# Multiplying tokens before they are divided by their rms, in two feed-forwards of a two-block transformer

## The chip, the cores and the metric

The kernel runs on one core of one Trainium2 chip. The metric is the device time of the whole kernel in microseconds (us). TensorE (PE in the profile) multiplies matrices, VectorE (DVE), ScalarE (ACT) and GpSimd (POOL) work on elements, and SyncE (SP) issues the DMAs. Each engine works through its own instructions in order and waits on semaphores that others raise.

## The reference

The reference is a stack of two transformer blocks of two layers each, for 256 latent tokens (with 256 context tokens beside them in most of the first block) of width 1024. The change concerns the feed-forwards of the second block and the last one of the first block. In the second block each layer is

```python
x = x + 0.5 * swiglu_2(rms_norm_2(x, ffn1_norm[l]), ffn1_w_gu[l], ffn1_w_down[l])
x = x + hybrid_mixer(rms_norm_2(x, mix_norm[l]), ...)
x = x + 0.5 * swiglu_2(rms_norm_2(x, ffn2_norm[l]), ffn2_w_gu[l], ffn2_w_down[l])
```

with

```python
def rms_norm_2(x, g, eps=NORM_EPS):
    y = xf * lax.rsqrt(jnp.mean(xf * xf, axis=-1, keepdims=True) + eps)
    return (y * g.astype(jnp.float32)).astype(x.dtype)

def swiglu_2(x, w_gu, w_down):
    g, u = jnp.split(x @ w_gu, 2, axis=-1)
    return (jax.nn.silu(g) * u) @ w_down
```

The hidden width is 2816. Feed-forward ffn2 of one layer is followed directly by ffn1 of the next; that happens twice among the feed-forwards of 256 tokens: from the first block's last ffn2 to layer 0's ffn1 of the second block, and from layer 0's ffn2 to layer 1's ffn1. The last feed-forward of the first block also has a shift, a scale and a gate from a condition.

## The kernel before

Tokens are kept transposed: `k.x` holds 8 chunks (KD) of 128 features by tokens. All weights stream through a ring of four slots (RING = 4) as "units" of a plan; unit u+4 is fetched by SyncE into its slot when TensorE has raised `unit_done` for unit u. Every float32 product is made of three passes over two parts: a high part (a rounded copy, made by ScalarE, `split_high`, L511) and a low part (the rest, made by VectorE, `split_low`, L519). The pairs of weight parts are four deep in these feed-forwards (`depth = 4`), so that the parts of unit u+4 are made while unit u is being finished. `product_of_parts` (L533) issues the three matmuls.

A feed-forward (`half_ffn`) runs through four stretches of units: 11 input units (hidden chunks 0 to 10), 8 output units, 11 input units, 8 output units. An input unit has gate and up tile of one hidden chunk, 2 x 8 chunks x 3 passes = 48 matmuls of 128 x 256; an output unit gives one chunk of x, 11 x 3 = 33 matmuls. After an input unit ScalarE applies silu (L725), VectorE multiplies by the up tile (L819), ScalarE copies the high part (L727) and VectorE takes the low part (L821). After an output unit VectorE adds the product to x (L836). In the last stretch ScalarE also squares each new chunk (L391) and GpSimd adds the squares of chunks 0 to 6 (L406).

Then `invert_rms` sums over features with matmuls by ones (L433), takes the root on ScalarE (L445), the reciprocal on VectorE (L450), and spreads the inverse rms over all partitions with matmuls (L438) into a PSUM bank, `k.spread`. Here the block of instructions ends, where all engines meet, and the next one starts (L690). The next feed-forward first makes its `normed` parts, chunk by chunk: VectorE scales x by gain and spread (L794), ScalarE copies the high part (L711), VectorE takes the low part (L806), and TensorE's first unit goes chunk by chunk behind them. The first two units' weight parts are made ahead, in the last stretch of the feed-forward before (`ahead=2`).

Of the kernel before, what the change touches and what calls it, by code (L numbers as in the profile page):

```python
# [13 lines left out]
P = 128  # L14
# [398 lines left out]

def invert_rms(k, block, tokens, last, bank=None):

# [240 lines left out]

def half_ffn(k, tokens, name, layer, gain, shift, gate, stream=None, ahead=0, between=lambda engine: None, spread=None):

# [5 lines left out]
    ready, pairs = k.ahead[specs[0].name], RING if stream is None else STREAM_PAIRS  # L664
    t = {n: k.tally("ffn_" + n) for n in ("scaled", "shifted", "normed", "silu_done", "gated", "hidden_high")}
    if ahead:
# [21 lines left out]

    ffn_buffers(k, tokens, depth)
    with nc.Block() as block:  # L690
        total_units = k.plan[-1].start + k.plan[-1].n
# [12 lines left out]
        def _(act):  # L704
            for q in range(ready, 1):
                split(split_high, act, 0, q)
            for c in range(KD):
# [11 lines left out]
            for s, spec in enumerate(specs):  # L719
                def unit_in(i, c, spec=spec, half=s // 2):  # L720
# [3 lines left out]
                    act.wait_ge(k.banks_free, i * RING + (spec.start + c + RING - 1))  # L724
                    nc.scalar.activation(row[:, T], k.psum[:, bank(spec, c), T], ACT.Silu).then_inc(t["silu_done"].sem, 1)  # L725
                    act.wait_ge(t["gated"].sem, i * RING + (t["gated"].base + n))
# [19 lines left out]
        def _(pe):  # L746

            for s, spec in enumerate(specs):
# [27 lines left out]
                if s == 0:  # L776
                    unit_in(0, 0, first_unit=True)
                    each_unit(pe, 1, 3, unit_in, looped(s))
                    each_unit(pe, 3, spec.n, unit_in, looped(s))
                elif s % 2 == 0:  # L780
                    each_unit(pe, 0, spec.n, unit_in, looped(s))
                else:
                    each_unit(pe, 0, spec.n, unit_out, looped(s))

        @block.vector
        def _(dve):
# [10 lines left out]

            scale(0)
            for c in range(KD):
                if c + 1 < KD:  # L800
# [9 lines left out]
                last.then_inc(t["normed"].sem, 1)  # L810
            for q in range(max(ready, 1), depth):
                split(split_low, dve, 0, q)
            between(dve)
            for s, spec in enumerate(specs):
                def unit_in(i, c, spec=spec, half=s // 2):
                    wait_product(k, dve, spec, i, c)
                    row, n = k.rows[(half * KH + c) % 2][:, T], half * KH + c + 1
                    dve.wait_ge(t["silu_done"].sem, i * RING + (t["silu_done"].base + n))
                    nc.vector.tensor_tensor(row, row, k.psum[:, bank(spec, c) + 1, T], ALU.mult).then_inc(t["gated"].sem, 1)  # L819
# [9 lines left out]
                def unit_out(i, c, spec=spec, s=s):  # L829
# [3 lines left out]
                    chunk = i * RING + c  # L833
                    for cond, part in (halves(tokens) if callable(gate) else [(0, T)]):
                        row = one(k.x, chunk, col=part)
                        last = nc.vector.scalar_tensor_tensor(row, k.psum[:, bank(spec, c), part],  # L836
                                                              gate(chunk, cond) if callable(gate) else gate, row,
                                                              ALU.mult, ALU.add)
                    last.then_inc(k.banks_free, 1)
                    if s < len(specs) - 1:  # L840
                        split(split_low, dve, i, at(spec, c) + depth)
                    elif c >= late:
                        split(split_low, dve, 0, at(spec, c) + depth - late)
                    if stream is not None:
# [6 lines left out]

        invert_rms(k, block, tokens, first + total - 1, spread)
    if stream is not None:
        stream.close()
    for name, n in dict(scaled=KD, shifted=KD, normed=KD, silu_done=KF, gated=KF, hidden_high=KF).items():
        t[name].close(n)
# [2286 lines left out]

def merge_branches(k, l, block):

# [5 lines left out]
         [k.y[:, c, :] for c in (6, 7)]]  # L3151
    first, ahead = spec.start, 1
    k.ahead[after.name] = ahead
# [31 lines left out]
    def _(act):  # L3185
# [19 lines left out]
        for c in range(out.n):  # L3205
            wait_product(k, act, out, 0, c)
            if c + 2 < out.n:
                split_high(k, act, 0, out.start + c + 2)
            elif c + 2 - out.n < ahead:
                split_high(k, act, 0, after.start + c + 2 - out.n)  # L3210
            act.wait_ge(k.banks_free, out.start + c + 1 + RING)
            for tt in range(2):
                square_chunk(k, act, LAT, c * 2 + tt)

    @block.vector
    def _(dve):
# [24 lines left out]
        for c in range(out.n):  # L3241
            if c + 2 < out.n:
                split_low(k, dve, 0, out.start + c + 2)
            elif c + 2 - out.n < ahead:
                split_low(k, dve, 0, after.start + c + 2 - out.n)
# [4 lines left out]
            last.then_inc(k.banks_free, 1)  # L3250

    sum_squares(k, block, LAT)
    invert_rms(k, block, LAT, out.start + out.n - 1)
    for name in names:
        t[name].close(KD)


def hybrid_mixer(k, l, gain):

# [35 lines left out]
    with k.nc.Block() as block:  # L3295
# [9 lines left out]
        gates_and_attention(k, l, block)  # L3305
        merge_branches(k, l, block)
    k.forget_ready.close(2), k.selector_landed.close(32)


def second_block(k, w):  # L3310
    k.cos2, k.sin2 = k.r_stage[:, 0, :], k.r_stage[:, 1, :]
    k.selector = w["selector"].rearrange("j (h t) -> j h t", h=4)
    for l in (0, 1):
        for m in ("ffn1", "mix", "ffn2"):
            at_gain = k.vec_at[f"{m}_b{l}"]
            gain = lambda c, cond, at_gain=at_gain: column(k.vec, at_gain + c)
            if m == "mix":
                hybrid_mixer(k, l, gain)
            else:
                half_ffn(k, LAT, m, f"_b{l}", gain, None, 0.5, ahead=2 if m == "ffn1" or l == 0 else 0)  # L3320

# [11 lines left out]
def program(nc, w, out):  # L3333
    rows, vec_at = vector_rows()
    _, const_at = constant_table()
    with ExitStack() as ctx:
# [55 lines left out]
        for l in (0, 1):  # L3392
# [6 lines left out]
            else:  # L3399
# [3 lines left out]
            parts = [sb(f"mixed_part{n}", [P, KD, tokens], F32R) for n in range(2)]  # L3403
            add_product_of_parts(k, k.spec(f"out{l}"), tokens, k.mix, parts, mix_gate(k), bank=7 if l == 0 else None)
            half_ffn(k, tokens, "ffn2", l, *modulated(k, 2), half_gate(k, 1), streams[1] if l == 0 else None, ahead=(1, 2)[l],
                     between=(lambda engine: None, rope_tables(k, w))[l])
        second_block(k, w)
        head_buffers(k)
# [19 lines left out]
```

## Time and profile before

| | |
|---|---|
| median of 3 runs | 3415.0 us (3414.61 to 3420.14) |
| profiled execution | 3425.85 us, its span 3424.1 us |
| mean granted TensorE clock | 0.969 |
| TensorE matmul busy | 3239.0 us, 95% of the span |
| VectorE, ScalarE, GpSimd busy | 1977.5 us (58%), 1420.1 us (41%), 193.0 us (6%) |
| DMA | 478.27 MB, mean 140 GB/s |

Times in the rows below are us from the span's start; the granted clock is given as a share of 2.4 GHz, so 0.5 is 1.2 GHz. The busy share is an average over all stages; what a change in one stage is worth is read from that stage's own rows. Some of the matmul records are missing from the trace, so that counts of them can fall a few per cent short.

### The profile page before, as it was taken

How to read it: one execution, taken by the hardware profiler on the slowest of the kernel's cores; microseconds unless marked ns; L12 is line 12 of the kernel's file. 1: busy time of each engine (PE TensorE's matmuls, PEld its weight loads, DVE VectorE, ACT ScalarE, POOL GpSimd, SP SyncE). 2: the span in 40 equal slices, each digit the busy share in tenths (PEclk: the TensorE clock that was granted, in tenths of full speed). 3: DMA queues.
4: the chain of work that ended last, by engine and by line, in shares of the span. 5: the costliest groups of instructions: out<-in, count | busy, mean ns of one | idle time of the engine just before them, and what ended most of it. 6: DMA issues, size and time to landing. Idle time of an engine off the chain costs nothing. (4 is left out here: it accounts for less than half of the span.)

```text
span 3424.1 us, 51000 instructions
## 1 busy us (share of the span) xinstructions
PE 3239.0 (95%) x20294; PEld 2878.2 (84%) x20294; DVE 1977.5 (58%) x2541; ACT 1420.1 (41%) x2342; POOL 193.0 (6%) x151
## 2 busy tenths in 40 slices
PE   5999999889999999999889999999999999999999
PEld 4878777468787788877579999899999999999898
DVE  4776759747777633344445555555455555655654
ACT  3333334643333322234344444355444444464443
POOL 1000011000000100020000100300000102100000
PEclk7999999989999999999999999999999999999999
DMA  7566632026666323332136656553556565544564
GB/s 221 157 181 181 168 94 78 13 68 180 176 192 179 104 83 108 87 92 89 47 100 181 176 154 183 158 161 100 151 149 186 166 183 153 171 125 114 166 182 130
DMA packets 769419, 478.27 MB, mean 140 GB/s; under 512 B 37973, under 2 KB 746164, under 8 KB 769092
## 3 DMA queue, kind: packets, MB, share of 16 engines
q1 hardware_dynamic: 767200, 474.88, 48.9%
q8 instruction: 137, 2.24, 0.3%
q10 hardware_dynamic: 2020, 0.64, 0.1%
q14 instruction: 62, 0.51, 0.1%
HBM read 474.40 MB, written 1.05 MB: 139 GB/s over the span
## 5 line engine op out<-in xcount | busy, mean ns | idle before, releaser
L533 PE MATMUL psum<-normed,weights_part 128*128 128x256 f32 (+1 forms) x11616 | 1829.6, 319 | 39.3 <-DVE normed L808 11.6
L533 PEld LDWEIGHTS psum<-normed,weights_part 128*128 128x128 f32 x11616 | 1657.4, 193 | 196.1 <-issue 42.1
L519 DVE TENSOR_TENSOR weights_part<-weights,weights_part 128x2048 fp32r<-128x2048 f32 (+1 forms) x413 | 885.7, 2147 | 614.7 <-ACT weights_part L511 614.4
L511 ACT ACTIVATE weights_part<-weights 128x2048 fp32r<-128x2048 f32 (+1 forms) x413 | 738.5, 1791 | 655.9 <-PE psum L533 417.3
L533 PE MATMUL psum<-hidden,weights_part 128*128 128x256 f32 (+1 forms) x4224 | 680.9, 323 | 0.4 <-DVE hidden L821 0.4
L533 PEld LDWEIGHTS psum<-hidden,weights_part 128*128 128x128 f32 x4224 | 614.5, 190 | 62.1 <-DVE hidden L821 0.8
L1003 DVE SCALAR_TENSOR_TENSOR stage<-weights,cond,stage 128x768 f32<-128x768 f32 x294 | 281.0, 1018 | 0.0
L406 POOL TENSOR_TENSOR square<-square,rinvs 128x256 f32<-128x256 f32 (+1 forms) x39 | 65.1, 1669 | 2797.0 <-ACT rinvs L391 2795.4
L725 ACT ACTIVATE rinvs<-psum 128x256 f32<-128x256 f32 (+1 forms) x88 | 39.8, 452 | 212.3 <-PE psum L533 212.3
L533 PE MATMUL psum<-weights_part,normed 128*128 128x256 f32 x960 | 119.1, 285 | 0.0
L533 PEld LDWEIGHTS psum<-weights_part,normed 128*128 128x128 f32 x960 | 116.3, 192 | 2.6 <-issue 2.5
L727 ACT ACTIVATE hidden<-rinvs 128x256 f32 (+3 forms) x88 | 43.9, 499 | 176.9 <-DVE rinvs L819 176.9
L727 ACT ACTIVATE hidden<-roots 128x256 f32 (+3 forms) x88 | 43.9, 499 | 172.7 <-DVE roots L819 172.7
L836 DVE SCALAR_TENSOR_TENSOR x<-psum,gate,x 128x256 f32<-128x256 f32 (+1 forms) x112 | 49.5, 478 | 112.9 <-PE psum L533 112.9
L725 ACT ACTIVATE roots<-psum 128x256 f32<-128x256 f32 (+1 forms) x88 | 40.0, 454 | 177.6 <-PE psum L533 177.3
L819 DVE TENSOR_TENSOR rinvs<-rinvs,psum 128x256 f32<-128x256 f32 (+1 forms) x88 | 45.4, 516 | 99.0 <-ACT rinvs L725 99.0
L1774 DVE SCALAR_TENSOR_TENSOR mix<-ypad,vec,mix 128x512 f32<-128x512 f32 x120 | 88.6, 774 | 1.1
L819 DVE TENSOR_TENSOR roots<-roots,psum 128x256 f32<-128x256 f32 (+1 forms) x88 | 45.3, 514 | 63.5 <-ACT roots L725 63.5
L821 DVE TENSOR_TENSOR hidden<-rinvs,hidden 128x256 f32 (+3 forms) x88 | 46.3, 526 | 60.8 <-ACT hidden L727 60.8
L821 DVE TENSOR_TENSOR hidden<-roots,hidden 128x256 f32 (+3 forms) x88 | 46.3, 526 | 60.8 <-ACT hidden L727 60.8
L533 PE MATMUL psum<-mixed_part,weights_part 128*128 128x512 f32 (+1 forms) x384 | 68.7, 342 | 4.7 <-DVE mixed_part L620 4.7
L533 PEld LDWEIGHTS psum<-mixed_part,weights_part 128*128 128x128 f32 x384 | 60.2, 193 | 13.5 <-issue 5.6
(441 smaller groups left out, 2445.0 us busy)
## 6 DMA issues: line engine op xcount, KB each, us to landing
weights<-in_l_ffn_w_in SPq DMA_DIRECT2D x176, 512.0 KB, 5.1
weights<-in_ffn_w_gu SPq DMA_DIRECT2D x176, 512.0 KB, 5.0
weights<-in_l_mod_w SPq DMA_DIRECT2D x168, 384.0 KB, 3.3
weights<-in_w_in SPq DMA_DIRECT2D x34, 1024.0 KB, 5.2
weights<-in_w_gate SPq DMA_DIRECT2D x64, 512.0 KB, 5.4
weights<-in_l_ffn_w_out SPq DMA_DIRECT2D x64, 384.0 KB, 4.1
weights<-in_ffn_w_down SPq DMA_DIRECT2D x64, 384.0 KB, 3.9
weights<-in_l_ffn_w_out SPq DMA_DIRECT2D x64, 320.0 KB, 3.3
```

Source lines behind the costliest of these rows:

```text
L406: k.nc.gpsimd.tensor_tensor(total, total, buffers[n % 2], ALU.add).then_inc(summed.sem, 1)
L511: k.nc.scalar.activation(k.parts[part][0][:, W], k.slots[slot][:, W], ACT.Copy).then_inc(k.high_done, 1)
L519: k.nc.vector.tensor_tensor(k.parts[part][1][:, W], k.slots[slot][:, W], k.parts[part][0][:, W].bitcast(F32), ALU.subtract).then_inc(k.spl ...
L533: mm = k.nc.tensor.matmul(to, left[a], right[b], start=first and n == 0, stop=last and n == len(PASSES) - 1)
L725: nc.scalar.activation(row[:, T], k.psum[:, bank(spec, c), T], ACT.Silu).then_inc(t["silu_done"].sem, 1)
L727: nc.scalar.activation(one(k.hidden[0], i * RING + c, col=T), row[:, T], ACT.Copy)\
L819: nc.vector.tensor_tensor(row, row, k.psum[:, bank(spec, c) + 1, T], ALU.mult).then_inc(t["gated"].sem, 1)
L821: nc.vector.tensor_tensor(one(k.hidden[1], i * RING + c, col=T), row, one(k.hidden[0], i * RING + c, col=T).bitcast(F32), ALU.subtract)\
L836: last = nc.vector.scalar_tensor_tensor(row, k.psum[:, bank(spec, c), part], gate(chunk, cond) if callable(gate) else gate, row, ALU.mult, ...
L1003: ins = k.nc.vector.scalar_tensor_tensor(total, self.buffer(n), scale, total, ALU.mult, ALU.add)
L1774: last = nc.vector.scalar_tensor_tensor(total, of, weight, total, ALU.mult, ALU.add)
```

## The change

Two feed-forwards, ffn1 of layers 0 and 1 of the second block, start without waiting for the inverse rms. Since the rms is one number per token, (x · gain / rms) @ W = ((x · gain) @ W) / rms.

- In the last stretch of the feed-forward before (`following`), ScalarE makes the high part of x · gain and VectorE the low part of each chunk as it is finished, into the place of `normed`.
- TensorE multiplies chunks 0 to 6 of the next unit 0 ahead of the sums of squares (`begin`), and chunk 7 between these sums and the spread (`finish`).
- The block that follows copies the spread into SBUF (`rms_copied`). In its input units VectorE multiplies the gate tile by the inverse rms before silu (`gate_scaled`); the up tile isn't scaled. In its output units VectorE multiplies the product by 0.5 and the inverse rms (`out_scaled`) and then adds it to x, with another instruction, where one did both.
- In all feed-forwards four deep, the low half of weights is made one unit later (`depth - late`, in all stretches and not in the last alone).
- `merge_branches` and `hybrid_mixer` get a `following` too, which is always None here, so nothing changes in what they issue.

```diff
@@ invert_rms(k, block, tokens, last, bank=None, following=None)
     @block.tensor
     def _(pe):
+        if following is not None:
+            following.begin(pe)
         pe.wait_ge(summed.sem, chunks_summed)
         pe.wait_ge(k.banks_free, RING + last)
...
         mm.then_inc(t["added"].sem, 1)
+        if following is not None:
+            following.finish(pe)
         pe.wait_ge(t["inverse"].sem, t["inverse"].base + 1)
...
+class Unscaled:
...
+    def high(self, act, c):
+        self.k.nc.scalar.activation(self.parts[0][:, c, :], self.k.x[:, c, 0:LAT], ACT.Copy, scale=self.gain(c, 0))\
+            .then_inc(self.highs.sem, 1)
+
+    def low(self, dve, c):
+        dve.wait_ge(self.highs.sem, self.highs.base + c + 1)
+        self.k.nc.vector.scalar_tensor_tensor(self.parts[1][:, c, :], self.k.x[:, c, 0:LAT], self.gain(c, 0),
+                                              self.parts[0][:, c, :].bitcast(F32), ALU.mult, ALU.subtract).then_inc(self.lows.sem, 1)
+
+    def chunks(self, pe, some):
+        for tile in range(2):
+            for kc in some:
+                if tile == 0:
+                    pe.wait_ge(self.lows.sem, self.lows.base + kc + 1)
+                mm = product_of_parts(self.k, self.k.psum[:, 2 * (self.spec.start % RING) + tile, 0:LAT],
+                                      [pair_tiles(w)[:, tile, kc] for w in self.weights], [x[:, kc, :] for x in self.parts],
+                                      kc == 0, kc == KD - 1)
+        return mm
+
+    def begin(self, pe):
+        _, self.weights = wait_parts(self.k, pe, 0, self.spec.start)
+        self.chunks(pe, range(KD - self.late))
+
+    def finish(self, pe):
+        self.chunks(pe, range(KD - self.late, KD)).then_inc(self.k.unit_done, 1)
...
@@ half_ffn, ScalarE
+                    if unscaled is not None:
+                        act.wait_ge(t["gate_scaled"].sem, i * RING + (t["gate_scaled"].base + n))
+                    nc.scalar.activation(row[:, T], k.psum[:, bank(spec, c), T] if unscaled is None else row[:, T], ACT.Silu)\
+                        .then_inc(t["silu_done"].sem, 1)
...
                     if last:
                         act.wait_ge(k.banks_free, spec.start + c + 1 + RING)
+                        if following is not None:
+                            following.high(act, c)
                         square_chunk(k, act, tokens, c)
@@ half_ffn, TensorE
-                    unit_in(0, 0, first_unit=True)
+                    if unscaled is None:
+                        unit_in(0, 0, first_unit=True)
                     each_unit(pe, 1, 3, unit_in, looped(s))
+                    if unscaled is not None:
+                        pe.wait_ge(t["rms_copied"].sem, t["rms_copied"].base + 1)
                     each_unit(pe, 3, spec.n, unit_in, looped(s))
@@ half_ffn, VectorE
+            if unscaled is None:
+                scale(0)
+            else:
+                nc.vector.tensor_copy(rms, k.spread).then_inc(t["rms_copied"].sem, 1)
+                dve.wait_ge(t["rms_copied"].sem, t["rms_copied"].base + 1)
...
-            for q in range(max(ready, 1), depth):
+            for q in range(max(ready, 1), depth - late):
                 split(split_low, dve, 0, q)
...
+                    if unscaled is not None:
+                        nc.vector.tensor_tensor(row, k.psum[:, bank(spec, c), T], rms, ALU.mult).then_inc(t["gate_scaled"].sem, 1)
...
-                    split(split_low, dve, i, at(spec, c) + depth)
+                    split(split_low, dve, i, at(spec, c) + depth - late)
...
+                    if unscaled is not None:
+                        row, total, n = one(k.x, chunk, col=T), sums[c % 2], (s // 2) * KD + c + 1
+                        dve.wait_ge(k.banks_free, i * RING + (spec.start + c + RING - 1))
+                        nc.vector.scalar_tensor_tensor(total, k.psum[:, bank(spec, c), T], gate, rms, ALU.mult, ALU.mult)\
+                            .then_inc(t["out_scaled"].sem, 1)
+                        if not last_spec:
+                            split(split_low, dve, i, at(spec, c) + depth - late)
+                        elif following is not None and c > 0:
+                            following.low(dve, c - 1)
+                        dve.wait_ge(t["out_scaled"].sem, i * RING + (t["out_scaled"].base + n))
+                        nc.vector.tensor_tensor(row, row, total, ALU.add).then_inc(k.banks_free, 1)
+                        if last_spec:
+                            split(split_low, dve, i, at(spec, c) + depth - late)
+                    else:
...
+                        if following is not None and last_spec and c > 0:
+                            following.low(dve, c - 1)
+                        split(split_low, dve, i, at(spec, c) + depth - late)
+                    if last_spec and following is not None and c == KD - 1:
+                        dve.wait_ge(k.banks_free, spec.start + c + 1 + RING)
+                        following.low(dve, c)
```

`following` is made by `unscaled_start(k, "ffn1", 0, 1)` in the first block's last feed-forward and by `unscaled_start(k, "ffn1", 1, 1)` in layer 0's ffn2, with `late = 1` chunk for `finish`; the block that follows gets it as `unscaled`.

## Rows read from the trace of the kernel before

**Rows 1.** Windows: length, busy us of each engine, clock, DMA share, GB/s.

```profile
1958.50:1975.70 17.20, 11.18 (x63) 10.79 (x63) 10.67 (x20) 7.59 (x14) 3.25 (x2) 0.70 0.29 79
...
2687.00:2704.00 17.00, 10.34 (x62) 9.99 (x63) 9.74 (x20) 7.19 (x15) 3.25 (x2) 0.70 0.29 79
2704.00:2889.00 185.00, 184.60 (x1537) 184.19 (x1535) 100.09 (x97) 85.86 (x92) 8.15 (x4) 1.00 0.63 181
```

**Rows 2.** Timeline, second transition: start, us, instructions, idle before.

```profile
2655.15 31.84 PE L533 MATMUL psum<-hidden,weights_part 128*128 128x256 f32 x264
...
2683.11 2.29 DVE L519 TENSOR_TENSOR weights_part<-weights,weights_part 128x2048 fp32r<-128x2048 f32 x1 [3.58 <-ACT weights_part L511]
...
2685.50 1.92 ACT L511 ACTIVATE weights_part<-weights 128x2048 fp32r<-128x2048 f32 x1 [2.12 <-DMA weights<-in_ffn_w_gu]
...
2687.80 2.53 POOL L406 TENSOR_TENSOR square<-square,rinvs 128x256 f32<-128x256 f32 x1 [1.80 <-ACT rinvs L391]
2689.66 0.42 DVE L836 SCALAR_TENSOR_TENSOR x<-psum,x 128x256 f32<-128x256 f32 x1
...
2690.47 0.72 POOL L406 TENSOR_TENSOR square<-square 128x256 f32<-128x256 f32 x1
...
2692.12 0.99 PE L433 MATMUL psum<-consts,rinvs 128*128 128x1 f32 x4
...
2693.67 1.22 PE L438 MATMUL psum<-consts,rms 128*128 128x128 f32 x4 [0.55 <-DVE rms L450]
2695.22 0.48 DVE L794 SCALAR_TENSOR_TENSOR roots<-x,vec,psum 128x256 f32<-128x256 f32 x1 [1.61 <-PEq L690]
...
2696.76 3.44 PE L533 MATMUL psum<-normed,weights_part 128*128 128x256 f32 x16 [1.87 <-DVE normed L806]
...
2704.05 6.75 SPq L333 DMA_DIRECT2D weights<-in_ffn_w_gu  x4
```

**Rows 3.** Timeline, first transition.

```profile
1929.82 28.72 PE L533 MATMUL psum<-hidden,weights_part 128*128 128x256 f32 x238
...
1956.42 1.92 ACT L511 ACTIVATE weights_part<-weights 128x2048 fp32r<-128x2048 f32 x1 [1.85 <-DMA weights<-in_ffn_w_gu]
...
1975.76 6.75 SPq L333 DMA_DIRECT2D weights<-in_ffn_w_gu  x4
```

**Rows 4.** Timeline, end of layer 1's ffn1, before the mixer.

```profile
2891.62 0.42 ACT L391 ACTIVATE rinvs<-x 128x256 f32<-128x256 f32 x1 [2.39 <-POOL square L406]
...
2892.44 0.61 PE L433 MATMUL psum<-consts,square 128*128 128x1 f32 x4 [3.45 <-POOL square L406]
...
2892.91 0.58 PE L433 MATMUL psum<-consts,rinvs 128*128 128x1 f32 x4
...
2894.05 1.07 PE L438 MATMUL psum<-consts,rms 128*128 128x128 f32 x4 [0.55 <-DVE rms L450]
```

**Rows 5.** Timeline of PE at two other gaps.

```profile
600.41 1.86 PE L1483 MATMUL psum<-consts,head_rows 128*96 128x128 f32 x8 [2.11 <-ACT head_keys L1633]
...
1731.91 6.35 PE L533 MATMUL psum<-mixed_part,weights_part 128*128 128x256 f32 x51 [2.12 <-DVE mixed_part L620]
```

**Rows 6.** Windows of PE behind these two gaps: length, busy us, clock, DMA.

```profile
600.00:604.00 4.00, 3.59 (x11) 0.57 0.00 0
1731.00:1735.00 4.00, 3.09 (x26) 1.00 0.02 6
```

**Rows 7.** Timeline, an input unit of layer 1's ffn1.

```profile
2711.98 0.36 ACT L725 ACTIVATE rinvs<-psum 128x256 f32<-128x256 f32 x1
...
2714.32 0.41 DVE L819 TENSOR_TENSOR rinvs<-rinvs,psum 128x256 f32<-128x256 f32 x1
2714.87 0.42 ACT L727 ACTIVATE hidden<-rinvs 128x256 f32 x1 [2.52 <-DVE rinvs L819]
```

**Rows 8.** Waits inside layer 1's ffn1, 2704 to 2889: us, times, longest.

```profile
PE psum L533 <- DVE hidden L821: 0.4, 1, 0.4
```

More of the change, by code:

```diff
@@ L654, in ffn_buffers, with __init__, close, half_ffn @@
     k.rows = [k.roots[:, 1, 0:tokens], k.rinvs[:, 1, 0:tokens]]
-def half_ffn(k, tokens, name, layer, gain, shift, gate, stream=None, ahead=0, between=lambda engine: None, spread=None):
+class Unscaled:
+    def __init__(self, k, spec, gain, late):
+        self.k, self.spec, self.gain, self.late = k, spec, gain, late
+        sb = region(k, PARTS_4)
+        self.parts = [sb(f"unscaled{n}", [P, KD, LAT], F32R) for n in range(2)]
+        self.highs, self.lows = k.tally("unscaled_high"), k.tally("unscaled_low")
+    def high(self, act, c):
[19 more added lines that the diff above has]
+        self.chunks(pe, range(KD - self.late, KD)).then_inc(self.k.unit_done, 1)
+    def close(self):
+        self.highs.close(KD), self.lows.close(KD)
+def half_ffn(k, tokens, name, layer, gain, shift, gate, stream=None, ahead=0, between=lambda engine: None, spread=None,
+             unscaled=None, following=None):
     nc, T = k.nc, slice(0, tokens)
@@ L689, in half_ffn @@
     ffn_buffers(k, tokens, depth)
+    if unscaled is not None:
+        k.normed = unscaled.parts
     with nc.Block() as block:
@@ L706, in _ @@
                 split(split_high, act, 0, q)
-            for c in range(KD):
+            for c in range(KD if unscaled is None else 0):
                 act.wait_ge(t["scaled"].sem, t["scaled"].base + c + 1)
@@ L833, in unit_out @@
                     chunk = i * RING + c
[L834 to L843, printed above, removed]
+                    last_spec = s == len(specs) - 1
+                    if unscaled is not None:
+                        row, total, n = one(k.x, chunk, col=T), sums[c % 2], (s // 2) * KD + c + 1
[11 more added lines that the diff above has]
+                    else:
+                        for cond, part in (halves(tokens) if callable(gate) else [(0, T)]):
+                            row = one(k.x, chunk, col=part)
+                            last = nc.vector.scalar_tensor_tensor(row, k.psum[:, bank(spec, c), part],
+                                                                  gate(chunk, cond) if callable(gate) else gate, row,
+                                                                  ALU.mult, ALU.add)
+                        last.then_inc(k.banks_free, 1)
+                        if following is not None and last_spec and c > 0:
+                            following.low(dve, c - 1)
+                        split(split_low, dve, i, at(spec, c) + depth - late)
@@ L850, in _ @@
                 stream.derive(dve)
-        invert_rms(k, block, tokens, first + total - 1, spread)
+        invert_rms(k, block, tokens, first + total - 1, spread, following)
+    if following is not None:
+        following.close()
     if stream is not None:
         stream.close()
-    for name, n in dict(scaled=KD, shifted=KD, normed=KD, silu_done=KF, gated=KF, hidden_high=KF).items():
+    normed_here = KD if unscaled is None else 0
+    for name, n in dict(scaled=normed_here, shifted=normed_here, normed=normed_here, silu_done=KF, gated=KF, hidden_high=KF,
+                        rms_copied=int(unscaled is not None), gate_scaled=KF if unscaled is not None else 0,
+                        out_scaled=2 * KD if unscaled is not None else 0).items():
         t[name].close(n)
@@ L3151, in merge_branches @@
          [k.y[:, c, :] for c in (6, 7)]]
-    first, ahead = spec.start, 1
+    first, ahead = spec.start, 1 if following is None else 2
     k.ahead[after.name] = ahead
@@ L3208, in _ @@
                 split_high(k, act, 0, out.start + c + 2)
-            elif c + 2 - out.n < ahead:
-                split_high(k, act, 0, after.start + c + 2 - out.n)
+            elif c + 2 == out.n:
+                split_high(k, act, 0, after.start)
             act.wait_ge(k.banks_free, out.start + c + 1 + RING)
+            if following is not None:
+                following.high(act, 2 * c), following.high(act, 2 * c + 1)
             for tt in range(2):
                 square_chunk(k, act, LAT, c * 2 + tt)
+        if ahead > 1:
+            split_high(k, act, 0, after.start + 1)
     @block.vector
@@ L3243, in _ @@
                 split_low(k, dve, 0, out.start + c + 2)
-            elif c + 2 - out.n < ahead:
-                split_low(k, dve, 0, after.start + c + 2 - out.n)
+            elif c + 2 == out.n:
+                split_low(k, dve, 0, after.start)
             slot = wait_product(k, dve, out, 0, c)
@@ L3250, in _, with hybrid_mixer @@
             last.then_inc(k.banks_free, 1)
+            if following is not None:
+                if c:
+                    following.low(dve, 2 * c - 2), following.low(dve, 2 * c - 1)
+                if c == out.n - 1:
+                    dve.wait_ge(k.banks_free, out.start + out.n + RING)
+                    following.low(dve, 2 * c), following.low(dve, 2 * c + 1)
+        if ahead > 1:
+            split_low(k, dve, 0, after.start + 1)
     sum_squares(k, block, LAT)
-    invert_rms(k, block, LAT, out.start + out.n - 1)
+    invert_rms(k, block, LAT, out.start + out.n - 1, None, following)
+    if following is not None:
+        following.close()
     for name in names:
         t[name].close(KD)
-def hybrid_mixer(k, l, gain):
+def hybrid_mixer(k, l, gain, following):
     sb = region(k, PARTS_2)
@@ L3313, in second_block @@
     for l in (0, 1):
[L3314 to L3320, printed above, removed]
+        half_ffn(k, LAT, "ffn1", f"_b{l}", gain_of(k, "ffn1", l), None, 0.5, ahead=2, unscaled=unscaled)
+        unscaled = None
+        hybrid_mixer(k, l, gain_of(k, "mix", l), unscaled)
+        following = unscaled_start(k, "ffn1", 1, 1) if l == 0 else None
+        half_ffn(k, LAT, "ffn2", f"_b{l}", gain_of(k, "ffn2", l), None, 0.5, ahead=2 if l == 0 else 0, unscaled=unscaled,
+                 following=following)
+        unscaled = following
 def head_buffers(k):
```

25 lines of the change are left out of this document (15 added, 10 removed).

## The prediction

> **What bounds the kernel now.** I read the busy shares on the page first, then windows, then the timeline of the two places that the change touches. The windows show where TensorE's idle time lies: inside a feed-forward of the second block it is busy for 184.6 of 185.0 us, at full clock, with VectorE busy for about 100 us and ScalarE for about 86 us; in the 17 us between the last output unit and the end of the next feed-forward's first unit it is busy for some 11 of 17.2 us and 10 of 17.0 us, at a mean clock of 0.70 [rows 1]. So a change inside the units is worth nothing while its engines stay under TensorE, and all that can be won lies in those two gaps. Full-clock price of a unit: 264 matmuls took 31.84 us, 0.1206 us each [rows 2]; an input unit has 48, 5.79 us, an output unit 33, 3.98 us.
>
> **The gap in detail** (layer 0's ffn2 to layer 1's ffn1; the other is alike). TensorE ends the last output product at 2686.99. x of chunk 7 comes only at 2689.66, as VectorE is in the low half of weights split behind a DMA. GpSimd's add of squares takes 2.53 us beside that low half and 0.72 us alone, so the last sum ends at 2691.19. Then sums of the squares, root, reciprocal, spread (to 2694.89), then scaling, and the first matmul of unit 0 at 2696.76, at half clock; the DMA that waits for the end of unit 0 is issued at 2704.05 [rows 2]. The first gap: product ends 1958.54, the DMA goes out at 1975.76 [rows 3]. From the end of the output to the end of unit 0 that is 17.0 and 17.2 us.
>
> **Part 1: the transitions.** Removed from the path: per transition 8 scalings on VectorE (0.48 us), 8 copies on ScalarE and 8 low halves, of which the wait for the first was on TensorE's path. Added: per chunk one ScalarE copy with the gain and one VectorE low half, in the last output section; TensorE goes from the output straight into chunks 0 to 6 of unit 0. I rerun the timeline of the gap at 2687 with them, ScalarE ops at 0.42 us [rows 7], low halves at 0.48 us, the scaling of the same form [rows 2].
> ScalarE: the split of unit 1's weights waits for its DMA until 2685.50 and ends at 2687.42 [rows 2]; then high(5) to 2687.8, a square, high(6) to 2688.4.
> VectorE: the low half of unit 0's weights first waits for low(4), so ends at 2686.14 instead of 2685.40, 0.85 us before TensorE wants it. x(6), then low(5) waits for high(5), to 2688.3; unit 1's low half to 2690.5; x(7) to 2690.85; low(6) to 2691.25; high(7), low(7) to 2691.85.
> TensorE: chunks 0 to 5 take 18 matmuls, 2.17 us, to 2689.2. It stands until low(6), 2.0 us, to 2691.25. 3 + 21 matmuls, 2.9 us: 2694.15. The 8 small matmuls of the sums, 1.1 us by the rows at full clock [rows 4]: 2695.25. Chunk 7, 6 matmuls, 0.72 us, covers root and reciprocal, which took 0.56 us between sums and spread [rows 2]: 2695.97. The spread, 1.07 us [rows 4]: 2697.0. All engines meet at the end of a block: the first VectorE instruction came 0.33 us after the spread [rows 2]; I take that for TensorE: unit 1 starts at 2697.35, against 2704.0. Gain 6.65 us.
> In the first gap weights landed earlier beside TensorE (split of unit 1 at 1956.42 [rows 3]), low(6) ends at 1962.2, and TensorE stands for 1.5 us. The same sum gives unit 1 at 1968.3, against 1975.7: 7.4 us. Together 14.05 us.
> GpSimd's last sum, held up by low(6) and low(7), would end by about 2693.1, one us before TensorE asks for it: hidden. If that cover were gone it would cost what it is late.
>
> **Part 2: the clock.** Those sums hold at full clock. In this trace the clock falls to 0.5 after some gaps and not after others of the same length: a 2.11 us gap before 600.41 is followed by a mean of 0.57 over 4 us, a 2.12 us gap before 1731.91 by 1.00 [rows 5, 6]. The short dips cost 0.43 x 4 = 1.7 us each. Bounds per transition: 0, and three times that, 5.1 us (17.2 us at 0.70, what the transition loses now [rows 1]). With stands of 1.5 and 2.0 us and the small matmuls behind them I take one short dip in the two transitions: -1.7 us.
>
> **Part 3: inside the two unscaled feed-forwards.** VectorE gets one gate multiply per input unit (0.41 us, the price of the multiply beside it, [rows 7]), one add per output unit (0.42), one copy of the rms. VectorE has 85 us to spare in 185 [rows 1]; 22 x 0.41 + 16 x 0.42 = 15.7 us fit. What counts is the relay after a product: gate 0.41, silu 0.36, multiply 0.41, copy 0.42 [rows 7], low 0.42 as x's update, then the low half of weights 2.29 [rows 2]: 4.3 us, some 4.8 with handovers, under 5.79. It is safe since low halves are moved one unit later (in all four-deep feed-forwards): VectorE then takes weights whose high half ScalarE did a unit ago, instead of waiting for ScalarE's 1.92 us [rows 2]. Weights are ready two to three units ahead, so the move costs TensorE nothing. At the turn from input to output units, the last hidden chunk was needed 30 matmuls, 3.6 us, after its product and waited for only 0.4 us in all [rows 8]; gate, silu, multiply, copy and low end about 2.4 us after the product when VectorE is not blocked. Bounds: gain 0.4, loss 0.5 us a feed-forward; I take 0. At the start, unit 2's low half is ready some 4.25 us after the block begins, while TensorE has unit 1 until 5.79: hidden, 1.5 us of cover.
>
> **Part 4: the way from these feed-forwards to the mixer.** x(7) comes one VectorE op later (0.45 us), but its square waited for GpSimd till 2891.62 and is only needed for the second half of the sums at 2892.91 [rows 4]: it slips to about 2892.3, hidden. What may not be hidden is GpSimd's sum, on which TensorE waits: the new add reads two SBUF operands, as the low half does, beside which the sum took 2.53 instead of 0.72 us [rows 2]. Bounds 0 and 0.8 us each (the add's 0.42, and x(6) pushing the low half by about 0.3); I take 0.4, -0.8 us for two.
> The Trainium skill (GPSIMD Engine Reference, section Specifications: "Shared with VectorE (contention with DVE instructions in a 2-port perf mode or with two SBUF inputs)") says the same of the add, and the trace's 2.53 against 0.72 agrees. By it the loss here would be the add's own time, 0.42 each, and without it none.
>
> **Sum.** 14.05 - 1.7 - 0.8 = 11.55 us. The profiled execution took 3425.85 us (its span 3424.1), 0.3% above the median of the runs, 3415.0. 3425.85 - 11.5 = 3414.3; carried to the median, 3403.5 us, -0.34%. A change under about 0.2%, 7 us, can't be told from none.
>
> **Rivals.**
> A. The forecast, 0.62: gain 9.5 to 13, 3402 to 3405.5.
> B. The clock stays full through both transitions, 0.14: 14.05 - 0.8, and a stand shorter than computed; gain 13 to 15.5, 3399.5 to 3402. For it: no gap above 2.0 us. Against: after the 2.11 us gap it fell [rows 5, 6].
> C. The clock falls as long as now in both, or the stand for low(6) is longer as low halves queue behind ScalarE, 0.12: 14.05 - 0.8 - 2 x 3.4 to 5.1, so 3 to 7 us, 3408 to 3412. For it: sums and spread leave TensorE almost empty for 2.5 us after the stand. Against: 24 full matmuls between.
> D. It doesn't do what it says, 0.07: the chain from the last x to the spread is untouched, so if low(6) came only with GpSimd's last sum at about 2693, TensorE would stand 1.8 us longer in each transition and the clock would fall as now: 14.05 - 0.8 - 3.6 - 10.2, about nothing; 3412 to 3416. For it: low(6) stands behind three VectorE instructions and a DMA. Against: none of these is longer than in the timeline.
> E. Slower, 0.05: the relay becomes the pace. If the low half had still to wait for the same unit's high half, the relay is 4.3 + 1.92 = 6.2 us against 5.79: 0.43 x 44 units = 19 us, net +7, 3422. It decides from 5.79 + 14/44 = 6.1 us a unit. Against: the order in the diff takes the 1.92 us off, and VectorE's busy share is 54%.
>
> **Numbers.** Likeliest 3403.5 us. Range 3399 to 3410.5, which holds A and B and the better half of C. Faster by over 0.2% (under 3408.2): A and B and a part of C, 0.82. Within 0.2%: the rest of C and D, 0.13. Slower: E, 0.05.
>
> **What the profile after will show.** TensorE's gap before the sums gone, split into a stand of 1.5 to 2 us on low(6) and next to nothing before unit 1; unit 1 starting 9.8 and 10.4 us after the last output product; half-clock stretches of at most 3.4 us at the two transitions, where now 10 us stand; in the unscaled feed-forwards TensorE still busy over 99%, 184 to 185 us long; no change in the mixers but under 1 us at their starts. Wrong would be: TensorE waiting for low halves in steady state, a transition over 14 us, or a sum of squares behind 2694.

## The result

The changed kernel took 3414.03 us (median of 20 runs, 3408.97 to 3422.8), the kernel before 3418.94 us (20 runs). The ratio is 0.9984, with a 95% interval of 0.9977 to 0.9991: some 5.5 us faster, small but clear of no change, where 11.5 us were forecast. In another comparison the same kernel had 0.9979 (0.9970 to 0.9988). Both intervals end short of the forecast ratio, 0.9966.

The profiled execution of the changed kernel has a span of 3414.3 us, 9.8 us less than that of before. Of this, 2.5 us were already there at 1757 us, in code that the change doesn't touch, so they say nothing about it. From here on I compare stretches that begin and end at the same instruction.

The first transition after, from the timeline (columns as in [rows 2]):

```profile
1937.73 21.76 PE L537 MATMUL psum<-hidden,weights_part 128*128 128x256 f32 x180
...
1959.33 2.32 PE L537 MATMUL psum<-unscaled,weights_part 128*128 128x256 f32 x18
...
1963.76 3.14 PE L537 MATMUL psum<-unscaled,weights_part 128*128 128x256 f32 x24 [2.11 <-DVE unscaled L675]
...
1967.54 0.95 PE L537 MATMUL psum<-unscaled,weights_part 128*128 128x256 f32 x6
...
1968.33 0.61 PE L442 MATMUL psum<-consts,rms 128*128 128x128 f32 x4
...
1969.41 15.83 PE L537 MATMUL psum<-unscaled,weights_part 128*128 128x256 f32 x130 [0.47 <-PEq L737]
```

The order is the forecast one: 18 matmuls of chunks 0 to 5, a stand until low(6), 24 matmuls, the sums, chunk 7, the spread, a block end of 0.47 us. Unit 1 starts 9.9 us after the last output product. Before, the time was 17.2 us by the DMA that the end of unit 0 releases [rows 3]; this DMA goes out a little after unit 1 has begun. The first output unit starts ten units of 5.77 us behind the start of unit 1 (in the changed kernel at 2027.08, against 1969.41), and before it started here, in the first and in the second unscaled feed-forward:

```profile
2033.17 27.06 PE L533 MATMUL psum<-hidden,weights_part 128*128 128x256 f32 x224
```

```profile
2761.46 8.80 PE L533 MATMUL psum<-hidden,weights_part 128*128 128x256 f32 x72
```

So unit 1 started at 1975.5 and at 2703.8, that is 17.0 and 16.8 us after the last output product. The first transition has won 7.0 us, at full clock throughout. The second transition:

```profile
2681.27 2.42 PE L537 MATMUL psum<-unscaled,weights_part 128*128 128x256 f32 x18
...
2682.57 2.84 DVE L523 TENSOR_TENSOR weights_part<-weights,weights_part 128x2048 fp32r<-128x2048 f32 x1
...
2683.41 2.59 POOL L406 TENSOR_TENSOR square<-square 128x256 f32<-128x256 f32 x1
2685.33 0.41 DVE L912 SCALAR_TENSOR_TENSOR x<-psum,x 128x256 f32<-128x256 f32 x1
...
2686.33 4.63 PE L537 MATMUL psum<-unscaled,weights_part 128*128 128x256 f32 x24 [2.64 <-DVE unscaled L675]
...
2693.48 6.71 PE L537 MATMUL psum<-unscaled,weights_part 128*128 128x256 f32 x54 [0.47 <-PEq L737]
```

Here TensorE stands for 2.64 us, and the 24 matmuls behind it take 4.63 instead of 3.14 us: the clock has fallen. Unit 1 starts 12.1 us after the last output product: 4.7 us won. Together 11.8 us, more than the whole kernel gained. The rest went elsewhere, and the wait list of TensorE names the place. These are its waits in the first block's last feed-forward, first of the kernel before, then of the changed one (us in total, times, longest):

```profile
PE psum L533 <- DVE weights_part L519: 2.3, 2, 1.7
```

```profile
PE psum L537 <- DVE weights_part L523: 4.4, 2, 2.8
```

The timeline of the kernel before at the start of that feed-forward:

```profile
1770.54 6.70 DVE L519 TENSOR_TENSOR weights_part<-weights,weights_part 128x2048 fp32r<-128x2048 f32 x3 [1.32 <-ACT weights_part L511]
...
1772.89 17.54 PE L533 MATMUL psum<-normed,weights_part 128*128 128x256 f32 x144 [1.66 <-DVE weights_part L519]
...
1791.04 21.13 PE L533 MATMUL psum<-normed,weights_part 128*128 128x256 f32 x174 [0.61 <-DVE weights_part L519]
```

and of the changed one:

```profile
1768.02 4.49 DVE L523 TENSOR_TENSOR weights_part<-weights,weights_part 128x2048 fp32r<-128x2048 f32 x2 [1.31 <-ACT weights_part L515]
...
1770.36 11.77 PE L537 MATMUL psum<-normed,weights_part 128*128 128x256 f32 x96 [1.59 <-DVE weights_part L523]
1772.51 0.27 DVE L2474 MEMSET stage<- 128x256 f32 x1
...
1781.07 0.42 DVE L880 TENSOR_TENSOR roots<-roots,psum 128x256 f32<-128x256 f32 x1 [5.14 <-ACT roots L774]
...
1782.54 2.29 DVE L523 TENSOR_TENSOR weights_part<-weights,weights_part 128x2048 fp32r<-128x2048 f32 x1
...
1784.96 27.30 PE L537 MATMUL psum<-normed,weights_part 128*128 128x256 f32 x213 [2.83 <-DVE weights_part L523]
```

Before, VectorE made three low halves of weights in a row and then the tables of rope angles for the second block (`between`); TensorE had 144 matmuls ahead of it. After, it makes two, then the tables, then waits over 5 us for ScalarE (which has tables of its own to make before the first silu), and only behind unit 0's work comes unit 3's low half, at 1782.54. TensorE has 96 matmuls ahead and stands for 2.83 instead of 0.61 us. A window over the unit that follows (length, busy us, clock, DMA) shows what the stand does besides: a mean clock of 0.71, so 1.7 us more.

```profile
1784.96:1790.75 5.79, 5.79 (x36) 0.71 0.40 113
```

From unit 1 to the last output product this feed-forward took 185.65 us before and 189.1 us after: 3.5 us lost, where the two rows (2.2 and 1.7 us) would give 3.9. At the mixers, TensorE's gap before the sums of squares went from 3.38 us at the first and 3.45 us at the second [rows 4] to these:

```profile
2157.78 0.85 PE L435 MATMUL psum<-consts,square 128*128 128x1 f32 x4 [3.82 <-POOL square L406]
...
2881.78 1.01 PE L435 MATMUL psum<-consts,square 128*128 128x1 f32 x4 [3.75 <-POOL square L406]
```

That is 0.4 and 0.3 us more wait, and with the clock, which was down earlier at the second one, the way from the last output product to the mixer's first matmul grew by 0.56 and 1.27 us. Inside the two unscaled feed-forwards, from unit 1 to the last output product, it is some 184.6 us in both kernels in the first; in the second it was 185.2 us and is 184.55. The stretches add up: -7.0 - 4.7 + 3.5 + 1.8 (the mixers) - 0.7 is -7.1 us. The two profiled executions differ by 7.3 us behind 1757 us, and both comparisons hold such a gain in their intervals (3.1 to 7.9 and 4.1 to 10.3 us).

### The profile page after: what moved, and what is told of

The parts are those of the page before. It is cut to its first block and busy times, and to the rows that moved or that the text cites. A ratio compares the mean times of both kernels' runs of the same rounds, so it can differ in the third digit from the quotient of the medians.

```text
span 3414.3 us, 51102 instructions
## 1 busy us (share of the span) xinstructions
PE 3232.6 (95%) x20294; PEld 2875.2 (84%) x20294; DVE 2002.8 (59%) x2603; ACT 1426.1 (42%) x2342; POOL 182.6 (5%) x151
## 5 line engine op out<-in xcount | busy, mean ns | idle before, releaser
L537 PE MATMUL psum<-normed,weights_part 128*128 128x256 f32 (+1 forms) x9504 | 1573.2, 327 | 37.8 <-DVE weights_part L523 13.4
L537 PEld LDWEIGHTS psum<-normed,weights_part 128*128 128x128 f32 x9504 | 1401.4, 193 | 194.1 <-issue 39.9
L537 PE MATMUL psum<-unscaled,weights_part 128*128 128x256 f32 x2112 | 257.1, 285 | 5.7 <-DVE unscaled L675 4.7
L537 PEld LDWEIGHTS psum<-unscaled,weights_part 128*128 128x128 f32 x2112 | 255.5, 193 | 6.5 <-DVE unscaled L675 5.2
L406 POOL TENSOR_TENSOR square<-square,rinvs 128x256 f32<-128x256 f32 (+1 forms) x39 | 57.2, 1467 | 2792.4 <-ACT rinvs L391 2790.8
L774 ACT ACTIVATE rinvs<-psum 128x512 f32<-128x512 f32 (+1 forms) x66 | 31.8, 482 | 214.5 <-PE psum L537 214.5
L774 ACT ACTIVATE roots<-psum 128x512 f32<-128x512 f32 (+1 forms) x66 | 31.9, 483 | 177.5 <-PE psum L537 177.3
```

The costliest lines, as they stand in the source:

```text
L406: k.nc.gpsimd.tensor_tensor(total, total, buffers[n % 2], ALU.add).then_inc(summed.sem, 1)
L537: mm = k.nc.tensor.matmul(to, left[a], right[b], start=first and n == 0, stop=last and n == len(PASSES) - 1)
L774: nc.scalar.activation(row[:, T], k.psum[:, bank(spec, c), T] if unscaled is None else row[:, T], ACT.Silu)\
```

## Experiments

**The theory** (M): the move of the low halves put unit 3's behind the tables, which costs 2.2 us of stand and up to 1.7 us of clock. **The rival** (N): the transitions gave less than their rows show, by phases of the clock elsewhere, and the move costs nothing. A third point was open too, whether the move was needed at all. Each kernel was timed in five rounds against the kernel before.

**1. The change without the move in the first block's last feed-forward.** `held` replaces `late` everywhere but in the last stretch:

```diff
     late = 1 if depth == 4 else 0
+    held = 0 if depth == 2 or callable(gate) else late
...
-            for q in range(max(ready, 1), depth - late):
+            for q in range(max(ready, 1), depth - held):
                 split(split_low, dve, 0, q)
```

> The change, but in the first block's last feed-forward the low halves of weights are taken where they were taken before (unit 3's ahead of the rope tables); the four of the second block keep the move. Theory M (the move puts unit 3's low half behind the rope tables on VectorE; TensorE stands 2.8 instead of 0.6 us and the clock falls for 3.4 us): 2.2 + 1.5 us come back, so 3.5 to 4 us faster than the change, some 9 us faster than the kernel before (ratio 0.9974), the stand back at 0.6 us. Rival N (the two transitions gave less than their own rows show, by clock phases elsewhere): no difference to the change, ratio 0.998 or above.

Measured: 3408.37 us, ratio 0.9967 (0.9954 to 0.9980), 11.3 us under before. The stand is back at 0.59 us:

```profile
1773.68 17.54 PE L537 MATMUL psum<-normed,weights_part 128*128 128x256 f32 x144 [1.55 <-DVE weights_part L523]
1791.81 8.42 PE L537 MATMUL psum<-normed,weights_part 128*128 128x256 f32 x68 [0.59 <-DVE weights_part L523]
```

M expected 9 us under before (0.9974), and the interval holds it; N expected 0.998 or above, which is where the interval ends, so that run 1 alone doesn't quite exclude N. With this one step put right the gain is about the forecast 11.5 us again; its interval is wide, 6.8 to 15.7 us.

**2. The move alone,** the kernel before with `depth - late` in all stretches:

> The kernel before with nothing but the move of the low halves by one unit in all four-deep feed-forwards. Theory M: 2.2 us of stand and up to 1.7 us of clock in the first block's last feed-forward, nothing in the other four: 2 to 4 us slower than before, ratio 1.0006 to 1.0012. Rival N: the same time as before, and TensorE's wait for unit 3 not longer.

Measured: ratio 1.0016 (1.0005 to 1.0028): slower by 1.7 to 9.6 us, TensorE's longest wait for a low half 2.8 us. N falls, since it expected the time of before. The middle, 5.5 us, is above M's 2 to 4; the interval holds M's.

**3 and 4. The move alone, split in two:** in the second block's four feed-forwards, and in the first block's last.

```diff
+    held = late if not callable(gate) else 0   # run 3; run 4: if callable(gate)
```

> The kernel before with the move of the low halves in the second block's four feed-forwards alone; no tables stand in VectorE's queue there. Theory M (what costs is the tables ahead of unit 3's low half): no difference, ratio 0.9995 to 1.0005, no new wait of TensorE. Rival (the move itself costs in every feed-forward): four fifths of what the move alone cost, ratio 1.0012 or above.

> The kernel before with the move of the low halves in the first block's last feed-forward alone. Theory M: all the cost of the move is here, 2.2 us of stand and 0 to 1.7 us of clock, ratio 1.0006 to 1.0016, with the stand of 2.8 us for unit 3. Rival (the move itself costs in every feed-forward): a fifth of it, ratio 1.0003.

Measured: 0.9990 (0.9981 to 0.9999) and 1.0013 (1.0004 to 1.0022). TensorE's waits for low halves in the first block's last feed-forward, first with the move in the second block, then with it in this one:

```profile
PE psum L533 <- DVE weights_part L519: 2.2, 2, 1.6
```

```profile
PE psum L533 <- DVE weights_part L519: 4.3, 2, 2.8
```

So the move costs in this one feed-forward, 4.4 us, 1.4 to 7.5 by the interval, and nothing in the four others, where no tables stand in the queue. No run moved the tables themselves; that it is they is read from the timeline above. For run 3 M had expected 0.9995 to 1.0005; that the move gains there, as the interval says by a hair, none of TensorE's waits shows, and it stays open.

**5. The change without any move:**

> The change with no low half moved in any feed-forward (only the last stretch, as before). Theory M for the tables: the stand of 2.8 us in the first block's last feed-forward is gone. What the prediction's rival E said: in the two unscaled feed-forwards the relay then holds ScalarE's high half too, 6.2 us against TensorE's 5.8 us a unit, up to 0.4 x 44 = 19 us lost. Rival: the high half waits for a DMA that lands late and VectorE has slack left, so TensorE never stands, and the time is that of the run that keeps the move in the second block, 9 us under before. TensorE's waits inside these feed-forwards tell which.

Measured: 3433.18 us, ratio 1.0037 (1.0024 to 1.0050): 12.6 us slower than before, 24 us slower than run 1. This is the prediction's rival E. The timeline of one unscaled feed-forward:

```profile
2005.24 2.29 DVE L523 TENSOR_TENSOR weights_part<-weights,weights_part 128x2048 fp32r<-128x2048 f32 x1 [1.24 <-ACT weights_part L515]
2007.45 0.42 DVE L879 TENSOR_TENSOR roots<-psum,rinvs 128x256 f32<-128x256 f32 x1
...
2011.15 2.29 DVE L523 TENSOR_TENSOR weights_part<-weights,weights_part 128x2048 fp32r<-128x2048 f32 x1 [1.25 <-ACT weights_part L515]
2013.36 0.42 DVE L879 TENSOR_TENSOR rinvs<-psum,rinvs 128x256 f32<-128x256 f32 x1
```

```profile
2023.32 3.76 PE L537 MATMUL psum<-hidden,weights_part 128*128 128x256 f32 x30
2031.03 30.93 PE L537 MATMUL psum<-hidden,weights_part 128*128 128x256 f32 x234 [3.96 <-DVE hidden L883]
...
2125.16 3.76 PE L537 MATMUL psum<-hidden,weights_part 128*128 128x256 f32 x30
2132.08 29.84 PE L537 MATMUL psum<-hidden,weights_part 128*128 128x256 f32 x234 [3.16 <-DVE hidden L883]
```

Each low half waits for a high half that ScalarE begins only behind the unit's hidden copy. The relay's step is 5.91 us against TensorE's 5.77 a unit. TensorE doesn't stand inside the eleven input units, as the parts are four deep; the lag is presented at the turn, when the first output unit wants the last hidden chunk: 3.96 and 3.16 us, and at half clock behind them (a clock of 0.50 and 0.57 over the next 4 us). In the other unscaled feed-forward the two waits are 4.03 and 3.07 us. Together 14.2 of the 24 us are such waits; both transitions had a dip of the clock too, where run 1 had one. The rival's sum (0.43 x 44 units, 19 us) had the right size and sign for this order. It had taken the step too long (6.2 us) and had no start lag and no clock in it.

**6. The order at the transitions.** Run 1, and VectorE takes unit 1's low half of weights behind low(7):

```diff
-                        elif c >= late - held:
+                        elif c >= late - held and not (following is not None and c == KD - 2):
                             split(split_low, dve, i, at(spec, c) + depth - late)
                     if last_spec and following is not None and c == KD - 1:
                         dve.wait_ge(k.banks_free, spec.start + c + 1 + RING)
                         following.low(dve, c)
+                        split(split_low, dve, i, at(spec, c) + depth - late - 1)
```

> As the first run here, and at both transitions VectorE takes unit 1's low half of weights after the low halves of the last two chunks of x, not before them. If that weight split is what TensorE stands on (2.1 and 2.6 us before chunk 6), both stands fall under 0.5 us and the clock dip behind the second goes (1.7 us): 4.5 to 6.5 us faster than the first run, some 14 us under before (ratio 0.996). Rival: ScalarE's high part of chunk 6, behind its own weight split, or GpSimd's sum comes next, and the stand only moves to the sums of squares: under 2 us gained.

Measured: 3400.92 us, ratio 0.9947 (0.9933 to 0.9962), 7 us under run 1, and every execution was faster than the fastest of run 1. The transition has no stand left but the block's end:

```profile
1954.17 5.20 PE L537 MATMUL psum<-unscaled,weights_part 128*128 128x256 f32 x42
...
1959.21 0.50 PE L435 MATMUL psum<-consts,square 128*128 128x1 f32 x4
...
1961.90 13.31 PE L537 MATMUL psum<-unscaled,weights_part 128*128 128x256 f32 x109 [0.47 <-PEq L738]
```

Unit 1 starts 7.6 us after the last output product, of which unit 0 itself is 5.8; at the second transition it is 7.6 us too. In run 1 it was 11.3 and 9.9 us, so the rows give 6.0 us for the two.

**7. Two chunks behind the sums.** Run 1 with `unscaled_start(k, "ffn1", l, 2)`, so that low(6) isn't wanted before the sums:

> As the run with the low half back before the tables, and chunks 6 and 7, not 7 alone, are multiplied behind the sums of squares. TensorE no longer needs low(6) before the sums. Theory: what then comes next is GpSimd's last sum, some 4.6 us after the last output product, against 4.3 us of matmuls, so the stand falls from 2 to 2.6 us to under 0.5 and the gain is about that of taking the low halves first: 4 to 6 us a kernel, ratio 0.995 to 0.9955. Rival: GpSimd's sum, held up beside VectorE's long low half, comes 2 us later still and the stand only changes its name: ratio 0.9965.

Measured: 3402.50 us, ratio 0.9950 (0.9936 to 0.9964). Another way round the same stand, at the same price: what TensorE stood on was low(6), behind the weight split.

**8. Only the second transition.** Run 1 with `following = None` in the first block:

> As the run with the low half back before the tables, but the first transition (first block to second) is made as before; only layer 1's ffn1 is unscaled. By the rows the first transition gives 7.1 us less 0.4 at its mixer, the second 4.9 to 6.6 less 0.4: this run keeps 4.5 to 6 us, ratio 0.9982 to 0.9987. Rival: one transition carries the whole gain: ratio 0.9967 or 1.000.

Measured: 3413.90 us, ratio 0.9981 (0.9972 to 0.9991), 6.5 us. About half of run 1's gain; the transitions share it. Its stand was 2.15 us and the clock stayed up (the 24 matmuls behind it took 3.13 us).

**9. The order at the mixers too.** Run 6, and the same swap in the last stretch of the two unscaled feed-forwards:

```diff
-                        if last_spec and c >= late - held:
+                        if last_spec and c >= late - held and c != KD - 2:
                             split(split_low, dve, i, at(spec, c) + depth - late)
+                        if last_spec and c == KD - 1:
+                            split(split_low, dve, i, at(spec, c) + depth - late - 1)
```

> As the run with the low halves first, and in the last stretch of the two unscaled feed-forwards too, VectorE takes the next section's second weight split after the last chunk of x. GpSimd's add of squares then runs beside no long low half (0.74 instead of 2.5 to 2.7 us) and the last chunk of x comes some 2 us earlier: if GpSimd's sum is what the mixers' starts wait for, each start comes 1.5 to 2 us earlier, 3 to 4 us in all, 17 to 22 us under before (ratio 0.9935 to 0.995). Rival: the split ends later and the mixer's second unit waits for it: no gain over 0.9947.

Measured: 3399.13 us, ratio 0.9939 (0.9925 to 0.9952), the fastest kernel here: 21 us under before. The 2.7 us that it has over run 6 are not clear of noise, as the intervals overlap; in the rows the ways from the last output product to the mixer's first matmul are 2.0 and 1.5 us shorter than in run 6. The timeline at the first mixer:

```profile
2148.18 0.72 POOL L406 TENSOR_TENSOR square<-square,rinvs 128x256 f32<-128x256 f32 x1 [0.34 <-ACT rinvs L391]
...
2149.05 0.97 POOL L406 TENSOR_TENSOR square<-square 128x256 f32<-128x256 f32 x1
...
2150.07 0.61 PE L435 MATMUL psum<-consts,square 128*128 128x1 f32 x4 [1.56 <-POOL square L406]
...
2152.29 1.22 PE L442 MATMUL psum<-consts,rms 128*128 128x128 f32 x4 [1.17 <-DVE rms L454]
```

GpSimd's adds are short and the last chunk of x no longer stands behind the split; the wait before the sums is 1.56 instead of run 6's 3.3 us, and 0.6 us go back since the reciprocal now stands behind the moved split (1.17 instead of 0.55 us).

**10. The change itself again,** beside runs 7 to 9:

> The change as it is, beside the runs of this call. Theory M (the move costs 2 to 4 us in the first block's last feed-forward): 5 to 7 us under before, ratio 0.998 to 0.9985, with the stand of 2.8 us for unit 3's low half in the trace. Rival N (the first comparison was a chip or a phase of the clock): within 2 us of the first run of the first call, 0.9967.

Measured: 3412.18 us, ratio 0.9979 (0.9970 to 0.9988), with the stand of 2.8 us. Against run 1 that leaves 4.1 us for the move, where its rows give 2.2 + 1.7; the intervals of the two overlap, so that the size of the cost rests on the rows and on run 4.

## Why the prediction was wrong

The range was 3399 to 3410.5 us, the likeliest time 3403.5 and the measured one 3414.03. Of these 10.5 us, 3.9 lie in the starting point: the forecast was carried to 3415.0 us, the median of three runs, and over 20 runs the kernel before took 3418.94. The range stood for gains of 4.5 to 16 us, so the measured gain, 4.9 us between the medians, is at its lower edge. The other 6.6 us are gain that was forecast and didn't come. The step that failed is in part 3: "Weights are ready two to three units ahead, so the move costs TensorE nothing." That holds in the steady state of a feed-forward, and runs 3 and 4 show where it doesn't: at the start of the first block's last feed-forward, in VectorE's queue, the tables stand between unit 2's low half and unit 0's work, and ScalarE's share of them holds the first silu. The change moved one instruction past all of that. I had costed the move from a unit in the middle of layer 1's ffn1, and had not read the start of the one feed-forward that has something else in its queue. TensorE's waits for low halves there (2.3 us already) were in the trace. The term was put at nothing and is worth 3.5 us in the rows and 4.4 us in run 4.

The other steps, against the rows after:

- **Part 1, transitions.** Unit 1 was to start 9.8 and 10.4 us after the last output product, it started 9.9 and 12.1 us after it, the second with the clock down. The times before, 17.2 and 17.0 us, were read from a DMA and are some 0.2 us too long each, so the forecast's 14.05 us were 0.4 us too many from the start. At the first, the stand for low(6) was 2.1 us where 1.5 were forecast, and the spread took 0.61 instead of 1.07 us; the two errors nearly cancel, which is luck. GpSimd's sum was hidden, as forecast.
- **Part 2, clock.** One short dip in the two transitions, as forecast, but in this execution: run 10, the same kernel, had one in each (behind stands of 2.03 and 2.78 us), run 5 too. Behind the stands of 2.64 to 2.83 us for a low half (in the profiled executions of the changed kernel and of runs 2, 4 and 10) the clock fell all six times. Of the seven at the transitions from 1.98 to 2.15 us (the changed kernel, runs 1, 5, 8 and 10) it fell behind 1.98, 2.03, 2.07 and 2.08 and stayed up behind 2.06, 2.11 and 2.15, so that at this length nothing could be told from the length. Run 1 shows both, the first transition and then the second; 24 matmuls take 4.63 us with the dip and 3.13 without. There was a third place for a dip, which part 3 had missed.

```profile
1963.24 4.63 PE L537 MATMUL psum<-unscaled,weights_part 128*128 128x256 f32 x24 [1.98 <-DVE unscaled L675]
...
2681.92 3.13 PE L537 MATMUL psum<-unscaled,weights_part 128*128 128x256 f32 x24 [2.06 <-DVE unscaled L675]
```

- **Part 3, relay.** TensorE didn't wait inside the unscaled feed-forwards (184.5 of 184.5 us). That the order in the diff was what made this so, and rival E the price without it, run 5 shows.
- **Part 4, mixers.** 0.4 and 0.3 us of wait, against 0.4 each; with the earlier dip 1.8 us in place of 0.8. The rows name GpSimd's sum as what the mixers waited for, and in run 9, where it comes earlier, the wait is shorter. The Trainium skill's sentence (GPSIMD Engine Reference, section Specifications: the SBUF interfaces are shared with VectorE, with contention for instructions with two SBUF inputs) agrees: 0.72 us for the add with the low half gone, 2.5 us and more beside it.

With the rows put in, the forecast's sum becomes 11.55 - 3.5 for the move - 1.0 for the mixers - 0.6 for the transitions (11.8 instead of 12.35) + 0.7 inside the second unscaled feed-forward, some 7.1 us, which is what the stretches add up to. The 11.55 us themselves were near run 1, which took 11.3 us off (6.8 to 15.7), and not the change.

## What to carry to other kernels

When an instruction is moved by a step in a loop that several sections share, read the queue at the start of each of them, not the steady state of one: what is special in a section (tables, a first unit, a hook) stands in the same queue. A lag of a tenth or two of a microsecond per unit behind deep buffers (0.14 us in run 5) shows up nowhere until a turn asks for the last result, and then all at once. And before a product that waits for the last of its inputs, put every long instruction that isn't needed yet behind it: that was worth 7 us here (run 6), where the idea itself had given 11 (run 1).

## What the runs showed of the hardware

GpSimd's add and VectorE's low half of weights hold each other up, and which suffers depends on the order of their starts. Low half first, by 0.35 us: the add takes 2.53 us, where alone it takes 0.72, and the low half 2.29 [rows 2]. Add first, by 0.05 us, as in most units of the changed kernel's last stretches ahead of the two transitions: the add takes 0.74 us and the low half 2.84:

```profile
1955.93 0.74 POOL L406 TENSOR_TENSOR square<-square 128x256 f32<-128x256 f32 x1 [4.23 <-ACT square L391]
1955.98 2.84 DVE L523 TENSOR_TENSOR weights_part<-weights,weights_part 128x2048 fp32r<-128x2048 f32 x1
```

The extra high half in ScalarE's queue and the extra low half in VectorE's shifted that order, which the change was not made for, and GpSimd's busy time in the whole kernel fell from 193.0 to 182.6 us.
